# Three more slots in the ring of weights, later stores of k, v and u, and paced requests in the second feed-forward

## The edit

The ring has 15 slots in place of 12. Slot 4 is a tensor of its own in the mixer's space, and slots 7 and 8 lie where x was, whose 80 own columns ScalarE first copies to x_own for the later residual. Unit 4 is now requested after the first k piece is used, and units 7 and 8 after hx and x_own are there. The requests of units 18 to 30 now stand ahead of the stores of v, k and u, and ScalarE no longer waits for these stores, as q_w and qi_w have changed places. From unit 29 on, a request waits for more use than its slot needs: three requests for five used units, but always at least four units ahead.

```diff
-SLOTS = 12
+SLOTS = 15
+HIDDEN_SLOT, X_SLOTS = 4, (7, 8)
+PACED = R_GU + SLOTS
+
+def used_before(r):
+    if r < PACED:
+        return r - SLOTS
+    return min(r - SLOTS + 2 * (r - PACED) // 3, r - 4)
...
-        x = sb("x", [P, C, T])
+        with ExitStack() as x_scope:
+            x = x_scope.enter_context(nc.sbuf_tensor("x", [P, C, T], F32))
+        ring_x = sb("ring_x", [P, len(X_SLOTS), UNIT])
...
-        ring = sb("ring", [P, SLOTS, UNIT])
+        ring = sb("ring", [P, SLOTS - 1 - len(X_SLOTS), UNIT])
...
+            x_own = mixer("x_own", [P, C, OUT])
+            ring_h = mixer("ring_h", [P, UNIT])
...
         def slot_of(r):
-            return ring[:, r % SLOTS, :]
+            s = r % SLOTS
+            if s == HIDDEN_SLOT:
+                return ring_h[:, :]
+            if s in X_SLOTS:
+                return ring_x[:, s - X_SLOTS[0], :]
+            return ring[:, s - (s > HIDDEN_SLOT) - len(X_SLOTS) * (s > X_SLOTS[-1]), :]
...
-                before = r - SLOTS
+                before = used_before(r)
                 if before >= 0:
                     sp.wait_ge(ring_used, len(HALVES) * (before + 1))
...
+            sp.wait_ge(used, NUMBER["kk", 0])
+            load_ring(HIDDEN_SLOT)
             sp.wait_ge(lo_ready, ALL_PIECES)
-            for r in range(4, 6):
+            for r in range(HIDDEN_SLOT + 1, X_SLOTS[0]):
                 load_ring(r)
+            sp.wait_ge(hx_ready, 1)
+            sp.wait_ge(x_own_ready, 1)
+            for r in X_SLOTS:
+                load_ring(r)
             sp.wait_ge(used, ALL_PIECES)
-            load_ring(6)
-            for r in range(7, R_GU + 4):
+            for r in range(X_SLOTS[-1] + 1, R_GU + 4):
                 load_ring(r)
             sp.wait_ge(kit_ready, 1)
             sp.dma_start(ik_out, kit[0:HD, AT:T]).then_inc(ik_stored, 16)
+            for r in range(R_GU + 4, R_GU + SLOTS + 2):
+                load_ring(r)
             sp.wait_ge(v_ready, 4)
             sp.dma_start(v_out, v_tok[:, 3, :]).then_inc(stored, 16)
...
-            for r in range(R_GU + 4, RING_UNITS):
+            for r in range(R_GU + SLOTS + 2, RING_UNITS):
                 load_ring(r)
...
+            copy(x_own[:, :, :], x[:, :, T - OUT:T]).then_inc(x_own_ready, 1)
...
-            act.wait_ge(stored, 16 * 3)
...
-                pool.tensor_tensor(x2[:, a:b, :], x[:, a:b, T - OUT:T], yc[:, a:b, :], ALU.add).then_inc(x2c_ready, 1)
+                pool.tensor_tensor(x2[:, a:b, :], x_own[:, a:b, :], yc[:, a:b, :], ALU.add).then_inc(x2c_ready, 1)
```

More of the change, by code:

```diff
@@ L321, in trunk @@
             conv_in = mixer("conv_in", [P, 3, 4, OWN])
-            q_w = mixer("q_w", [P, 3, QB])
             ke = mixer("ke", [P, T])
@@ L332, in trunk @@
                 pt_sample = turned_scope.enter_context(nc.sbuf_tensor("pt_sample", [P, SAMPLES, SD], F32))
-            qi_w = mixer("qi_w", [P, 3, QB])
+            with ExitStack() as query_scope:
+                qi_w = query_scope.enter_context(nc.sbuf_tensor("qi_w", [P, 3, QB], F32))
+            q_w = mixer("q_w", [P, 3, QB])
             q_b = mixer("q_b", [P, PT, P])
+            x_own = mixer("x_own", [P, C, OUT])
+            ring_h = mixer("ring_h", [P, UNIT])
         table = lambda name: tab[:, TAB[name][0]:TAB[name][1]]
@@ L442, in trunk @@
             "hx_ready", "wi_raw_done", "wi_cols_ready"))
+        x_own_ready = sem("x_own_ready")
         ki_done, kie_ready, ki_mean_done, kivar_ready = (sem(n) for n in (
```

## The computation

```python
def trunk_layer(x, ...):
    x = x + 0.5 * swiglu(rmsnorm(x, ffn1_norm), w_gate1, w_up1, w_down1)     # d_ff 2816
    h = rmsnorm(x, mix_norm)
    z = h @ w_in                       # gb, gc, xv | q, k, v | qi, ki, wi
    u = gc * xv
    conv_out = gb * causal_conv3(u, conv_state)
    q, k = rope(rmsnorm(q)), rope(rmsnorm(k));  qi, ki = rope(qi), rope(rmsnorm(ki))
    score = einsum(relu(qi . ki_all), wi)        # 8 index heads
    sel = top_k(score, n_sel)                    # 128 of a prompt's keys, 68 of a stream's
    attn = softmax(q . k_all[sel]) @ v_all[sel]  # 8 heads of 64, 2 kv heads
    x = x + concat(conv_out, attn) @ w_out
    x = x + 0.5 * swiglu(rmsnorm(x, ffn2_norm), w_gate2, w_up2, w_down2)
    return x, k, v, ki, conv_state
```

## Baseline

| what | before |
|---|---|
| time, median of 2 runs | 571.57 us (568.78 to 574.36) |
| time of the profiled execution | 575.93 us |
| its span on the slowest core (core 5) | 574.1 us |
| spans of the eight cores | 562.5 to 574.1 us |
| TensorE matmul busy | 539.3 us (94%) |
| VectorE busy | 381.0 us (66%) |
| ScalarE busy | 213.9 us (37%) |
| GpSimd busy | 42.0 us (7%) |
| chain that ended last | TensorE 79%, VectorE 10%, issue 4%, DMA 3% |
| bytes moved by DMA | 90.92 MB |

### Profiler output for the unedited kernel

How to read it: one execution, slowest core, us unless ns; L and a number is a source line. 1 busy time by engine, 2 the same in 40 slices (tenths; PEclk the granted TensorE clock), 3 DMA queues, 4 the chain that set the end, 5 groups by cost and what they waited for, 6 DMA issues and landing times.

```text
span 574.1 us, 13242 instructions; the slowest of 8 cores (562.5 to 574.1 us)
## 1 busy us (share of the span) xinstructions
PE 539.3 (94%) x5585; PEld 486.7 (85%) x5585; DVE 381.0 (66%) x694; ACT 213.9 (37%) x432; POOL 42.0 (7%) x54
## 2 busy tenths in 40 slices
PE   5999899999999999999999979989998988878898
PEld 4887799999999999999999967867697677868898
DVE  2769977979797997979797975863798522212200
ACT  4844545444454455444544452511322510000000
POOL 0010000000000000000000000352057200000000
PEclk7999899999999999999999998979999998888788
DMA  8522533333333232223333128630599999999900
GB/s 212 197 88 67 145 111 111 111 111 111 111 110 112 75 115 96 62 101 108 110 111 111 38 73 280 243 123 26 153 303 333 308 348 318 326 308 320 317 19 14
DMA packets 19723, 90.92 MB, mean 158 GB/s; under 512 B 2896, under 2 KB 3792, under 8 KB 13648
## 3 DMA queue, kind: packets, MB, share of 16 engines
q1 hardware_dynamic: 19376, 89.99, 48.8%
q10 hardware_dynamic: 288, 0.09, 0.1%
HBM read 89.44 MB, written 0.62 MB: 157 GB/s over the span
## 4 chain that ended last, share of the span: by engine, by line
PE 79%; DVE 10%; issue 4%; DMA 3%; ACT 2%; POOL 1%; SPq 1%; POOLq 0%; ACTq 0%; DVEq 0%
PE ps L927 16%; PE ps L655 10%; PE ps L657 10%; PE ps L656 10%; PE ps L596 9%; PE ps L597 9%; PE ps L598 8%; DVE score L1433 2%; DVE top L1432 2%; DMA x<-xt 1%; DMA raw_dn<-dn 1%; PE ps L693 1%; POOL sqacc L1526 1%; PE ps L859 1%; DVE wl L1197 1%
## 5 line engine op out<-in xcount | busy, mean ns | idle before, releaser
L655 PE MATMUL ps<-xt_h,wh 128*128 128x256 f32 x288 | 81.6, 283 | 2.5 <-ACT snap L979 2.5
L657 PE MATMUL ps<-xt_h,wl 128*128 128x256 f32 x288 | 81.7, 284 | 0.0
L656 PE MATMUL ps<-xt_l,wh 128*128 128x256 f32 x288 | 81.6, 283 | 0.0
L927 PE MATMUL ps<-hn,ring 128*64 128x80 f32 x1408 | 60.8, 254 | 13.7 <-issue 13.7
L596 PE MATMUL ps<-hid,wh 128*128 128x512 f32 x176 | 69.6, 396 | 3.2 <-DVE x L1324 3.2
L927 PEld LDWEIGHTS ps<-hn,ring 128*64 128x64 f32 x1408 | 58.7, 154 | 15.4 <-issue 15.2
L597 PE MATMUL ps<-hid,wh 128*128 128x512 f32 x176 | 69.6, 396 | 0.0
L598 PE MATMUL ps<-hid,wl 128*128 128x512 f32 x176 | 69.1, 393 | 0.0
L655 PE MATMUL ps<-xh,wh 128*128 128x256 f32 x216 | 61.9, 286 | 0.8 <-DVE wl L1197 0.8
L656 PE MATMUL ps<-xl,wh 128*128 128x256 f32 x216 | 61.6, 285 | 0.0
L657 PE MATMUL ps<-xh,wl 128*128 128x256 f32 x216 | 61.6, 285 | 0.0
(11 more groups left out here) (219 smaller groups left out, 961.7 us busy)
## 6 DMA issues: line engine op xcount, KB each, us to landing
raw<-gu SPq DMA_DIRECT2D x44, 512.0 KB, 4.2
ring<-gu SPq DMA_DIRECT2D x22, 1024.0 KB, 9.8
raw_dn<-dn SPq DMA_DIRECT2D x22, 512.0 KB, 4.7
ring<-dn SPq DMA_DIRECT2D x11, 1024.0 KB, 7.9
ring<-win SPq DMA_DIRECT2D x10, 1024.0 KB, 13.2
ring<-wout SPq DMA_DIRECT2D x4, 1024.0 KB, 18.8
x<-xt SPq DMA_DIRECT2D x4, 512.0 KB, 11.0
raw<-wkk SPq DMA_DIRECT2D x2, 512.0 KB, 8.2
```

The costliest lines, as they stand in the source:

```text
L655: pe.matmul(out, ah, bh, start=fresh, stop=False, skip_group_check=True)
L656: pe.matmul(out, ah, bl, start=False, stop=False, skip_group_check=True)
L657: mm = pe.matmul(out, al, bh, start=False, stop=last, skip_group_check=True)
L927: mm = pe.matmul(out[h:h + 64], w[:, at * P + h:at * P + h + 64], operand, start=first, stop=last, skip_group_check=True)
```

## Forecast, written ahead of the run

TensorE, last to finish, was taken to idle in the second feed-forward on instructions late behind ring traffic. 571.6 - 9.5 (gate and up) + 1.5 (down and early stretch) = 563.6 us; predicted 563.5, between 556.5 and 570.

## Measured

Change in run time: -1.4%.

The changed kernel took 565.67 us, median of 11 runs, beside 572.95 us, median of 10 runs, of the kernel before on the same chips. The ratio is 0.9857 with a 95% interval of 0.9813 to 0.9900, a gain of about 8.2 us (572.95 x 0.0143). The profiled execution took 562.17 us, with spans of 554.8 to 560.4 us on the eight cores.

The account below looks back on a forecast made before the run.

Parts of the forecast that it names:

- What bounds the stage: Second feed-forward: TensorE waits not for data but for instructions late behind ring traffic, about 14 us of matmul idle.
- Gate and up, forecast 9.5 us shorter: Second feed-forward's gate and up part, 74.8 us for 22 units: paced requests shrink stalls, a little over half of 16.5 us.
- Down and the stretch at 385 us, forecast 1.5 us longer: Ring traffic now reaches into the second feed-forward's down part and the stretch at 385 us, adding 1.5 us.
- The copy of x's own columns: ScalarE's copy was to fall into its idle time; no time was added for it.
- The sum: Whole kernel: 571.6 - 9.5 + 1.5 = 563.6 us.
- three units arrive earlier. That alone moves no end: Ring: three more slots and an idle DMA stretch at 390 us bring three units earlier, with no gain by itself.
- the ceiling: Most that gate and up could gain: 74.8 - 22 x 2.65 = 16.5 us, at the down part's time per unit.
- The other side: Stalls independent of queue fullness stay; late requests slow the down part's first seven units, 5 us more: 577 us; no separate chance.

## Afterwards

### Why the prediction was right, and where it was off

The main cause of the gain is that the held-back requests leave gaps in the DMA queues during the second feed-forward, so that TensorE's own instructions arrive sooner. In the kernel before, the ring kept the DMA engines at a share of 0.99 through the gate and up part, and TensorE lost 15.3 us there without waiting for any data: each of its longer stops ended 0.8 to 1.6 us after a 16 KB packet of its instruction queue had landed. In the changed kernel, whose requests wait for more use from unit 29 on, the share is 0.78 and that part takes 63.0 us for 72.8, as a mean over the eight cores. Two experiments show the cause from both sides. With the late weight units cut to 64 KB each, at unchanged instructions, the idle time of the second feed-forward fell to 1.0 us, where two traces of the changed kernel have 12.6 and 7.6 us. With 256 KB of data that nobody reads added behind each paced request, the whole gain went: 574.8 us, 1.0006 of the kernel before, where the changed kernel ran 568.9 us on the same chip; nearly all of the difference within the second feed-forward, 5.6 of 5.8 us, was idle time of TensorE.

Point by point:

- **What bounds the stage.** The prediction read that TensorE does not wait for data there but for its instructions, behind the ring's traffic. This held. The stops stand 127 matmuls apart, one block of about 256 instructions, and no wait for ring data shows in the changed kernel's second feed-forward on any of the eight cores.
- **Gate and up, forecast 9.5 us shorter.** It became 9.8 us shorter (72.8 to 63.0).
- **Down and the stretch at 385 us, forecast 1.5 us longer.** The down part became 1.7 us longer (27.1 to 28.9, rounded), as traffic now reaches into it: its DMA share went from 0.14 to 0.66 and its idle time from 1.0 to 3.4 us. The early stretch cost nothing that shows: the stage begins 1.3 us earlier than before.
- **The copy of x's own columns.** It took 0.72 us on ScalarE at 374.9 us, and the start of the stage shows no loss, as forecast.
- **The sum.** Forecast 571.6 - 9.5 + 1.5 = 563.6 us, 8.0 us of gain; measured 565.67 us, and 8.2 us by the ratio. The pair's median of the kernel before was 572.95 us, not the 571.57 us of its first two runs.
- **A step that missed: "three units arrive earlier. That alone moves no end".** With pacing alone taken back, the 15 slots with early units and late stores still gave a ratio of 0.9942 (0.9891 to 0.9992), 3.4 us at its middle. Pacing alone, on 12 slots, gave 0.9895 (0.9855 to 0.9936), 6.1 us. The two parts together make 1.6%, the whole change 1.4%. These two ran apart from the pair that measured the whole change, and the first interval ends just below 1. So pacing carries most, and slots, early units and later stores together some. With 12 slots the paced requests have to follow each other more closely (DMA share 0.85 for 0.78 in gate and up), which fits a share for the slots in how wide the gaps can be, but is not shown apart. Where the unpaced 15 slots win their own 3.4 us was not found.
- **A step with the right sum and the wrong parts: the ceiling.** It counted 2.65 us a unit from the down part of one core at a granted clock of 0.81 and put all of the 9.5 us down to idle time. In the first pair of traces the idle time in gate and up fell 6.1 us (15.3 to 9.2), and over the whole second feed-forward only 3.8 us (16.4 to 12.6). The rest of the 8.1 us came from matmul busy time, which fell from 83.5 to 79.2 us at a granted clock that rose from about 0.92 to 0.97. Nothing in the forecast gave that part, so its close sum is in part luck. A higher clock is not the cause of the gain, though: when both kernels were run again beside the extra-loads kernel, the mean granted clock over the whole run was 0.957 for the changed kernel and 0.964 before, and yet the cores' mean span was 7.3 us shorter (567.0 to 559.7). In the trace taken there the changed kernel's second feed-forward took 93.7 us, with 7.6 us idle and 86.1 us busy at a granted clock of 0.86. Why the clock rose in the first pair stays open.
- **The other side.** The prediction's way to 577 us needed stalls that do not depend on how full the queues are. The run with late units of 64 KB, whose idle time was 1.0 us, rules that out.

### What to carry to other kernels

When a stage of many small matmuls idles on "issue" while the DMA share is at 1, count the instructions between two stops and look when the packets of the instruction queue land. If the stops stand one program block (here about 254 instructions) apart and end just after a packet has landed, the program competes with the data, and slower requests can make the kernel faster, as they did here. A ring of buffers should then be refilled at the rate of use, and not as soon as a slot is free, with enough units landed ahead that the pace can stay under the engines' full rate to the end. Test it by removing bytes at unchanged instructions, and by adding bytes that nobody waits for.

### What the runs showed of the hardware

- **Behind data traffic, TensorE's program came late by up to 3.3 us a block.** The stops on core 5 lasted 0.2 to 3.0 us in the kernel before, where the DMA share was 0.99, and 0.3 to 3.3 us in the changed one. A block of 127 matmuls with their weight loads lasts 4.65 us in the chain at a granted clock of 1.00, and its packet takes 0.9 to 1.9 us from start to landing. With the late traffic taken away, crossings cost 1.0 us in the whole stage.
- **TensorE went on 0.8 to 1.6 us after its block had landed,** with a median of 1.4 us over the 154 longer stops of the two kernels. In the run without the late traffic only seven such stops were left on the eight cores, and they ended 1.3 to 1.5 us after the landing.
- **A lower mean granted clock did not mean more matmul time.** On one chip, the gate and up part had a granted clock of 0.92 with 14.7 us idle, 0.89 with 8.2 us, and 0.86 with 1.0 us. Its matmul busy time, length less idle, was 57.4, 57.3 and 57.0 us, so the clock took back nothing of what the gaps gave. Without gaps a gate and up unit took 2.64 us there (58.0 / 22), where the fastest down part in the first trace of the kernel before took 2.21 us (24.3 / 11, core 2, granted clock 1.00). In many windows the granted clock was 0.80 to 0.87, between the two levels of 1.2 and 2.4 GHz. The Trainium skill ("TensorE: Matmul & The Clock Gate", Part 1) names a further state at 13/16, or 81.2%; the windows at 0.80 to 0.82 agree with it.
